# Column sums of squares one matmul group later, in all norms of a two-layer streaming encoder

## What was changed

The step `sq` is now ScalarE's alone, and the matmuls that add the columns are a step of their own, `sqm`, which stands about one matmul group behind it in the list. `fin` and the `sc` steps stand behind the last `sqm`, in most places one group later than before. The squares of the very first tile keep their order. The release of a square buffer and the start of `fin` now hang on `sqm`; no instruction is added or taken away.

```diff
--- before.py
+++ after.py
@@ -104,9 +104,11 @@
 def closing(nm, n):
 
     out = [[] for _ in range(n)]
-    out[1] = [("sq", nm, 6, 2), ("fin", nm)]
+    out[0] = [("sq", nm, 6, 2), ("sqm", nm, 4, 2)]
+    out[1] = [("sqm", nm, 6, 2)]
+    out[2] = [("fin", nm)]
     for c in range(8):
-        out[2 + c * (n - 2) // 8].append(("sc", nm, c))
+        out[3 + c * (n - 3) // 8].append(("sc", nm, c))
     return out
 
 
@@ -121,7 +123,7 @@
     def put(*some):
         for st in some:
             kind = st[0]
-            if kind == "sq":
+            if kind == "sqm":
                 if st[2] == 0:
                     bk.take("mb" if st[1][0] in ("lq", "lk") else "nb", ("norm", st[1]))
             elif kind in ("unit", "oc", "up", "down", "lat", "kr", "krj"):
@@ -142,8 +144,15 @@
     def squares(nm):
         return [("sq", nm, c, 2) for c in (0, 2, 4, 6)]
 
+    def sums(nm):
+        return [("sqm", nm, c, 2) for c in (0, 2, 4, 6)]
+
+    def scales(nm):
+        return [("sc", nm, c) for c in range(8)]
+
     def opened(nm):
-        return [("sq", nm, 6, 2), ("fin", nm)] + [("sc", nm, c) for c in range(8)]
+
+        return [[("sq", nm, 6, 2), ("sqm", nm, 4, 2)], [("sqm", nm, 6, 2)], [("fin", nm)] + scales(nm)]
 
     def out_tiles(which, tt, nm, beside=()):
         for oc in range(8):
@@ -151,6 +160,8 @@
             fill(beside, oc)
             if oc in (3, 5, 7):
                 put(("sq", nm, oc - 3, 2))
+            if oc in (5, 7):
+                put(("sqm", nm, oc - 5, 2))
 
 
     def unit(j, tt, beside=()):
@@ -160,14 +171,15 @@
         put(("conv", j, tt))
 
     def beside_units(nm):
-        q = squares(nm)
-        sc = [("sc", nm, c) for c in range(8)]
+        q, m, sc = squares(nm), sums(nm), scales(nm)
         if nm == ("n0", 1):
-            return [[], [[], [], q + [("fin", nm)]], [sc[0:2], sc[2:4], sc[4:6]], [sc[6:8]]]
-        return [[q[0:1], q[1:2], q[2:3]], [[q[3], ("fin", nm)], [], sc[0:4]], [[], [], sc[4:8]], []]
-
-    put(*squares(("n0", 0)), ("fin", ("n0", 0)))
-    put(*[("sc", ("n0", 0), c) for c in range(8)])
+            return [[], [[], q[0:2], q[2:4] + m[0:2]], [m[2:4], [("fin", nm)], sc[0:3]], [sc[3:6], sc[6:8]]]
+        return [[q[0:1], q[1:2] + m[0:1], q[2:3] + m[1:2]], [q[3:4] + m[2:3], m[3:4], [("fin", nm)]],
+                [sc[0:3], sc[3:6], sc[6:8]], []]
+
+    for a, b in zip(squares(("n0", 0)), sums(("n0", 0))):
+        put(a, b)
+    put(("fin", ("n0", 0)), *scales(("n0", 0)))
     for tt in range(3):
         f = beside_units(("n0", tt + 1))
         for j in range(4):
@@ -192,9 +204,14 @@
         fillers = []
         lag = []
 
-        def up(j, tt, after_first=(), downs=()):
-            put(("up", l, j, tt, 0), *after_first)
-            put(("up", l, j, tt, 1), ("taps", l, j, tt))
+        def up(j, tt, downs=()):
+            put(("up", l, j, tt, 0))
+            if opening:
+                put(*opening.pop(0))
+            put(("up", l, j, tt, 1))
+            if opening:
+                put(*opening.pop(0))
+            put(("taps", l, j, tt))
             while lag:
                 put(lag.pop(0))
             gate = ("gate", l, j, tt)
@@ -221,10 +238,11 @@
                     ds, todo = todo[:per], todo[per:]
                     if (j, tt) == (0, 0):
                         put(("edge", l))
-                        up(0, 0, opening)
+                        up(0, 0)
+                    else:
+                        up(j, tt, ds)
+                    if (j, tt) == (0, 1):
                         bk.resize("mb", 8)
-                    else:
-                        up(j, tt, (), ds)
                 if j + 3 < NHC:
                     put(("wup", l, j + 3))
             if 0 < gi < LASTG:
@@ -245,8 +263,9 @@
         put(("kr", tt))
         fill(beside, 5)
         q, k = ("lq", tt), ("lk", tt)
-        return [[("sq", q, 0, 2)], [("sq", q, 2, 1), ("fin", q), ("krj", tt)], [("sq", k, 0, 2), ("fin", k)],
-                [("sc", q, 0), ("sc", q, 1)], [("sc", q, 2), ("sc", k, 0)], [("sc", k, 1)]]
+        return [[("sq", q, 0, 2)], [("sq", q, 2, 1), ("sqm", q, 0, 2), ("krj", tt)],
+                [("sq", k, 0, 2), ("sqm", q, 2, 1)], [("fin", q), ("sqm", k, 0, 2)],
+                [("fin", k), ("sc", q, 0), ("sc", q, 1)], [("sc", q, 2), ("sc", k, 0), ("sc", k, 1)]]
 
     put(("sin",), ("wa", "uk"))
     out_tiles("down0", 0, ("n2", 0))
@@ -302,7 +321,8 @@
         out_tiles("down1", tt, ("n4", tt), closing(("n4", tt - 1), 8) if tt else ())
         if tt:
             put(("store", tt - 1))
-    put(*opened(("n4", 3)))
+    for some in opened(("n4", 3)):
+        put(*some)
     put(("last store",))
     return steps, bk
 
@@ -504,15 +524,15 @@
 
             for st in steps:
                 kind = st[0]
-                if kind == "sq":
+                if kind == "sqm":
                     _, nm, c0, n = st
                     product = ("norm", nm)
                     if c0 == 0:
                         pe.wait_ge(*cb_in.at("cb"))
                         bank_free(product)
-                    pe.wait_ge(*act_done.at(st))
+                    pe.wait_ge(*act_done.at(("sq",) + st[1:]))
                     for i in range(n):
-                        ins = q.matmul(bank(product), ones, sq_slot(st)[:, i * TT:(i + 1) * TT],
+                        ins = q.matmul(bank(product), ones, sq_slot(("sq",) + st[1:])[:, i * TT:(i + 1) * TT],
                                        start=(c0 + i == 0), stop=(c0 + i == N_CHUNKS.get(nm[0], 8) - 1))
                     ins.then_inc(*pe_done.up(st))
                 elif kind == "unit":
@@ -652,7 +672,7 @@
                 if kind == "sq":
                     _, nm, c0, n = st
                     if sq_no[st] >= 2:
-                        act.wait_ge(*pe_done.at(sq_of[sq_no[st] - 2]))
+                        act.wait_ge(*pe_done.at(("sqm",) + sq_of[sq_no[st] - 2][1:]))
                     for c in range(c0, c0 + n):
                         if nm[0] == "n0":
                             act.wait_ge(*(x_in[c // 2].at("x") if nm[1] == 0 else x_in[3 + nm[1]].at("x")))
@@ -668,7 +688,7 @@
                     nm = st[1]
                     last = [s_ for s_ in sq_no if s_[1] == nm][-1]
                     before = fin_before.get(st)
-                    act.wait_ge(*pe_done.at(last))
+                    act.wait_ge(*pe_done.at(("sqm",) + last[1:]))
                     act.wait_ge(*dve_done.at("eps"))
                     if before is not None:
                         act.wait_ge(*dve_done.at(("sc", before, N_CHUNKS.get(before[0], 8) - 1)))
```

## The program it belongs to

```python
D_MODEL = 1024; SEQ = 2048; Q_LORA = 384; KV_LORA = 256; D_FF = 2816; EPS = 1e-6

def rms_norm(x, g):
    y = x * lax.rsqrt(jnp.mean(x * x, axis=-1, keepdims=True) + EPS)
    return y * g

def conv_ffn(h, w_up, conv_w, conv_b, w_down):
    g, v = jnp.split(h @ w_up, 2, axis=-1)
    g = causal_dwconv(g, conv_w) + conv_b
    return (jax.nn.silu(g) * v) @ w_down

# layer 0
h = h + short_conv_mixer(rms_norm(h, attn_norm[0]), ...)
h = h + conv_ffn(rms_norm(h, ffn_norm[0]), ...)
# shared keys and values
hn = rms_norm(h, kv_in_norm)
c_kv = rms_norm(hn @ w_dkv, kv_latent_norm)
k_rope, k_nope, v = rope(hn @ w_kr, positions), c_kv @ w_uk, c_kv @ w_uv
# layer 1
c_q = rms_norm(rms_norm(h, attn_norm[1]) @ w_dq, q_latent_norm)
h = h + attention(c_q @ w_uq, k_nope, k_rope, v) @ w_o
h = h + conv_ffn(rms_norm(h, ffn_norm[1]), ...)
return rms_norm(h, final_norm)
```

## Where the time went without the edit

| | before |
|---|---|
| time, median of 3 runs | 1702.02 us (1698.14 to 1825.79) |
| time of the profiled execution | 1698.23 us |
| its span, slowest core | 1696.2 us |
| TensorE matmul busy | 1597.1 us (94%) |
| VectorE busy | 1191.0 us (70%) |
| ScalarE busy | 566.6 us (33%) |
| column-sum matmuls (L515) | 55.0 us, 178 recorded |
| granted TensorE clock, mean by core | 0.993 to 0.995 |

### One profiled run, no edit

The page is one execution under the profiler, slowest core; times in us unless marked ns, Lnnn a source line. Parts: engine busy times, 40 slices in busy tenths (PEclk is TensorE's granted clock), DMA queues, the critical chain, the costliest instruction groups (busy, mean ns, idle before and its releaser), DMA issues.

```text
span 1696.2 us, 22456 instructions; the slowest of 8 cores (1692.3 to 1696.2 us)
## 1 busy us (share of the span) xinstructions
PE 1597.1 (94%) x7551; PEld 733.1 (43%) x7704; DVE 1191.0 (70%) x1864; ACT 566.6 (33%) x1009; POOL 81.4 (5%) x112
## 2 busy tenths in 40 slices
PE   5899999999999999887899999999999999999996
PEld 2344444344444444333444444444444444444442
DVE  2876666777779977653866666655678777777767
ACT  3211133322222222444355555563332222222233
POOL 0000000302000000000000000010000000000000
PEclk9999999999999999999999999999999999999998
DMA  9622303222132312010000000050311131312104
GB/s 178 149 38 34 80 1 62 39 68 50 25 50 38 56 26 38 1 15 7 6 6 6 6 6 6 1 88 1 61 30 24 25 60 25 54 28 48 25 1 198
DMA packets 28302, 70.32 MB, mean 41 GB/s; under 512 B 1696, under 2 KB 2976, under 8 KB 27168
## 3 DMA queue, kind: packets, MB, share of 16 engines
q0 software_dynamic: 25024, 47.78, 17.8%
q1 hardware_dynamic: 3168, 21.11, 3.6%
HBM read 108.27 MB, written 8.39 MB: 69 GB/s over the span
## 4 chain that ended last, share of the span: by engine, by line
PE 84%; DVE 8%; issue 3%; ACT 3%; DMA 2%; DVEq 0%; ACTq 0%; another core or an unknown queue 0%; SPq 0%; POOLq 0%
PE ps L552 31%; PE ps L567 17%; PE ps L526 9%; PE ps L543 6%; PE ps L646 3%; PE ps L632 3%; PE ps L645 3%; PE ps L630 3%; PE ps L582 2%; PE ps L515 2%; PE ps L601 2%; DVE sb_sq L908 1%; DMA sb_h<-xT 1%; ACT sb_sq L666 1%; PE ps L619 1%
## 5 line engine op out<-in xcount | busy, mean ns | idle before, releaser
L552 PE MATMUL ps<-sb_A,sb_W 128*128 128x512 bf16 x2760 | 629.2, 379 | 6.8 <-DVE sb_B L837 2.8
L552 PEld LDWEIGHTS ps<-sb_A,sb_W 128*128 128x128 bf16 x2816 | 273.5, 98 | 342.0 <-issue 16.3
L567 PE MATMUL ps<-sb_B,sb_W 128*128 128x512 bf16 x1379 | 328.1, 379 | 5.5 <-DVE sb_B L837 4.0
L755 DVE TENSOR_TENSOR sb_h<-ps,sb_h 128x512 f32<-128x512 f32 x384 | 259.7, 688 | 69.9 <-PE ps L543 41.1
L697 ACT ACTIVATE sb_E<-sb_E,sb_cst 128x512 f32<-128x512 f32 x176 | 127.0, 722 | 424.1 <-DVE sb_E L829 424.1
L567 PEld LDWEIGHTS ps<-sb_B,sb_W 128*128 128x128 bf16 x1408 | 137.4, 98 | 171.1 <-issue 5.8
L823 DVE TENSOR_SCALAR sb_E<-sb_Dg,sb_cst 128x512 f32<-128x512 f32 x176 | 86.1, 489 | 155.7 <-ACT sb_Dg L693 155.5
L526 PE MATMUL ps<-sb_A,sb_W 128*128 128x512 bf16 x752 | 171.0, 386 | 11.1 <-DMA sb_W<-w_in 10.4
L693 ACT COPY sb_Dg<-ps 128x512 f32<-128x512 f32 x176 | 101.9, 579 | 175.6 <-PE ps L552 172.7
L719 ACT ACTIVATE sb_E<-ps 128x512 bf16<-128x512 f32 x192 | 114.5, 597 | 103.6 <-PE ps L632 102.4
L829 DVE SCALAR_TENSOR_TENSOR sb_E<-sb_Dg,sb_cst,sb_E 128x512 f32<-128x512 f32 x176 | 132.8, 754 | 18.7 <-DVE sb_E L826 0.5
(11 more groups left out here) (85 smaller groups left out, 1076.6 us busy)
## 6 DMA issues: line engine op xcount, KB each, us to landing
sb_W<-w_up POOLq DMA_DIRECT2D x44, 512.0 KB, 5.3
sb_W<-w_down POOLq DMA_DIRECT2D x10, 1024.0 KB, 10.7
sb_W<-w_in POOLq DMA_DIRECT2D x8, 768.0 KB, 9.0
sb_h<-xT SPq DMA_DIRECT2D x3, 2048.0 KB, 12.7
outT<-sb_h SPq DMA_DIRECT2D x3, 2048.0 KB, 7.1
sb_h<-xT SPq DMA_DIRECT2D x4, 512.0 KB, 8.6
sb_W<-w_out POOLq DMA_DIRECT2D x1, 2048.0 KB, 17.9
sb_W<-w_o POOLq DMA_DIRECT2D x8, 256.0 KB, 9.9
```

The source lines that it names most:

```text
L552: ins = q.matmul(bank(st), wv[:, k, half, :], As(k, tt), start=(k == 0), stop=(k == 7))
L567: ins = q.matmul(bank(st), dn_slot(gi)[:, j - GROUPS[gi][0], oc * 128:(oc + 1) * 128], ab(j, tt), start=((gi, j) == todo[0]), stop=((gi, j ...
L755: q.tensor_tensor(out=H(oc, tt), in0=bank(product), in1=H(oc, tt), op=ALU.add).then_inc(*dve_done.up(("read", product)))
```

## Timing with the edit

New time over old: 0.9882, so faster.

| | before | after |
|---|---|---|
| time, median | 1701.34 us (4 runs) | 1681.72 us (4 runs) |
| time after over before, 95% interval | | 0.9882 [0.985, 0.9913] |
| span of the profiled execution, slowest core | 1696.2 us | 1675.1 us |
| TensorE matmul busy | 1597.1 us (94%) | 1604.4 us (96%) |
| VectorE busy | 1191.0 us (70%) | 1187.6 us (71%) |

The kernel is 19.6 us faster by these medians. One run in each set of four was a slow one (1825.79 us before, 1892.96 us after), and the ratio leaves both out. The busy time of TensorE seems to rise only because the trace of the slowest core before lacked 153 matmul records (7551 against 7704): the cores with all records show 1603.2 to 1607.1 us before and 1602.5 to 1605.4 us after.

A forecast was written before the change was run, and what follows sets the result against it. TensorE was taken to bound the kernel, busy 1597.1 of 1696.2 us; about 19 and some 4 us of waits go, about 1.5 us of tail and another 1.5 us of new waits return: net about 20 us, 1683 us (1676 to 1696).

The forecast's parts named there:

- The main mechanism: Whole kernel: TensorE, working in order, stands before column-sum matmuls until ScalarE has squared their chunk; 29.7 us in 23 waits.
- The term for the stages around it: Last down projection of layer 0 and latent projections, 640 to 800 us: about 19 of 20.8 us of waits go.
- The term for the waits elsewhere: Outside 640 to 800 us: some 4 of the 8.9 us of TensorE's waits on squares go.
- The tail: Last tile: scalings start one group of 1.3 us later with VectorE already behind, lengthening the end by about 1.5 us.
- The reading beside the forecast: Last tile: VectorE is already 8 us behind, as TensorE ends at 1674.4 and the last addition at 1682.9 us.
- The term of about 1.5 us for new waits: Down stages: an addition and a scaling per group nearly fill VectorE, so another 1.5 us may come back as waits.
- the example given for it: After the last latent matmul at 758.36 us ScalarE copies the bank, squares for 1.07 us; TensorE goes on at 761.85.
- The strongest way to the other side: Output stages: later scalings put VectorE behind, sixteen tiles wait some 1.5 us again, costing 24 us; kernel about 1706 us.

## Review

### Why the prediction was right

The forecast was 1683 us, with 1676 to 1696 us as its range; 1681.72 us was measured, 19.6 us less than before where about 20 us had been forecast. The main mechanism held. That the total came so close is partly luck: the stages gained more than was forecast, and new waits took more, and the two errors nearly cancel.

- The main cause: TensorE, which is busy for 94% of the span, no longer stands before column sums whose squares aren't there yet, in the latent projections and the last tile of the down projection beside them. The stage from its first to its last matmul fell from 75.0 to 58.5 us, while TensorE's busy time in it stayed at 58.8 and 58.9 us. These 16.5 us are most of the gain. With the latents' norms alone changed the kernel took 1690.68 us (the kernel before took 1700.22 us beside it) and the stage was 12.0 us shorter; with all other norms changed and the latents' left as they were it took 1690.36 us and the stage was 4.9 us shorter.
- The term for the stages around it, about 19 of 20.8 us of waits from the last down projection of layer 0 to the latents, held as waits: 1.5 us of them were left. As time it was too small, for the two stretches they lie in became 22.3 us shorter. The stretch of FFN 0 and its down projection gave 5.8 us, more than the 3.2 us by which its waits on squares shrank (4.8 to 1.6 us). One part of this was in no term: before, seven of eight cores had TensorE at half clock for some 3 us after the wait of 3.5 us in the first tile of the down projection, and took 1.6 to 1.7 us longer than the eighth, which kept its clock; after the shorter wait of 1.6 us the clock stayed up on all eight. Another 0.4 us is two column-sum matmuls that now run behind the stretch. The last 0.7 us or so was not traced. That one group of 1.74 us covers nearly all of a wait of up to 3.5 us was not so: of that wait 1.6 us were left.
- The term for the waits elsewhere, some 4 us, came in at 3.2 us in the last down projection, of which 2.5 us are waits on squares and 0.4 us two column-sum matmuls that now run behind it. What the first stage gave (1.9 us in the mean) can't be told from the scatter of its weight loads.
- The tail was forecast to grow by about 1.5 us, since VectorE closes the last tile with its scalings one group later. This held: VectorE's last addition ended 1.25 us later against the last down matmul on every core; the whole tail grew by 0.9 us in the mean, with the scatter of what follows VectorE's last scaling in it. The reading beside the forecast was wrong, though: VectorE was not 8 us behind. 1674.4 us is where the chain of waits passes from TensorE to VectorE; TensorE's down matmuls ran on to 1681.9 us, and VectorE's last addition ended at 1682.9 us, 1 us behind them.
- The term of about 1.5 us for new waits was put in the wrong place and was too small. Nothing of the kind came in the down projections. TensorE instead caught up with the late scalings when each FFN opens: six waits of up to 0.3 us, 1.7 us per FFN, in total 3.4 us. With the closing of these two norms alone put back behind the first FFN group, both stretches returned to their old times (482.1 us against 483.9 us in the second) and the kernel took 1675.58 us. Another 1.6 us came back behind the latent stage: with the latents alone changed, that stretch grew in the same way, so it belongs to their later steps; which of these it is was not tried apart. New waits thus took about 5 us where 1.5 us had been forecast.
- One statement was wrong, though its price was right: that the waiting sum directly follows the group whose result it squares. In the example given for it, in the latent projections, the square didn't need that group. Its data had been ready since 756.98 us, and it started at 760.64 us, since it stood in ScalarE's list behind the copy of a group that it does not read. With ScalarE's squares alone moved ahead of those copies, and every sum, inverse norm and scaling left in place, the kernel took 1688.64 us against 1700.22 us and the stage shrank by 12.1 us. Holding the sums back hides ScalarE's delay; moving the squares up removes most of it. What that left, 6.5 us in 6 waits, came almost all from inverse norms that ScalarE still did right ahead of the square. In the down projection itself the longest wait was of another kind: there the square started 0.1 us after VectorE's addition, and VectorE was what came late.
- The strongest way to the other side, later scalings that make each output tile wait some 1.5 us again, didn't come about: the last down projection was 3.2 us shorter.

### What to carry to other kernels

When an engine waits for a short instruction of another, look at when the data of that instruction were ready, and what stood ahead of it in its own queue. If it was ready early, it can be moved up where it is made, or its consumer moved back where it is used; for the same norms moving the squares up took 12.1 us off the stage, and holding the sums and inverse norms back, as the change does, 16.5 us. Move only what waits: where the sums had not waited, as at the opening of the FFNs, moving the end of the norm (last sums, inverse norm and scalings) one group back cost 3.6 us, since TensorE then reached the fourth tile while VectorE was still scaling it.

### What the hardware showed that was not expected

A wait can cost more than its own length. Before, core 0, around the 3.5 us wait that ended at 691.8 us (window, PE busy, PEld, DVE, ACT and POOL busy, then the granted clock):

```profile
688.00:691.00 3.00, 0.32 (x2) 0.00 (x0) 2.97 (x4) 1.37 (x3) 0.00 (x0) 1.00 0.00 0
691.00:693.00 2.00, 1.18 (x3) 0.43 (x4) 0.72 (x2) 1.74 (x2) 0.00 (x0) 0.65 0.00 0
693.00:695.00 2.00, 2.00 (x6) 0.73 (x5) 0.00 (x0) 0.00 (x0) 0.00 (x0) 0.50 0.00 0
695.00:697.00 2.00, 2.00 (x10) 0.88 (x9) 1.03 (x2) 0.00 (x0) 0.00 (x0) 1.00 0.00 0
```

Between 693 and 695 us the granted clock is 0.50, the 1.2 GHz level, and it was partly lowered from 691 us on. This is the chain of core 0 there, first before and then after the change:

```profile
687.45 0.94 DVE sb_W L872
...
689.24 1.30 DVE sb_h L755 x2
...
690.62 1.06 ACT sb_sq L666
...
691.82 1.01 PE ps L515 x2
692.84 3.72 PE ps L567 x12
```

```profile
694.69 0.59 PE ps L535 x2
695.28 2.59 PE ps L587 x12
```

The twelve matmuls behind the sum took 3.72 us, and 2.59 us at a granted clock of 1.00. The rows also show what the wait was for: VectorE's two additions ended at 690.54 us, and the square followed at once. From 687 to 699 us the granted clock is 0.86 on seven cores, and 1.00 on core 6 with its equal wait of 3.51 us; core 6's stretch from the first down matmul to the latents took 400.6 us against 402.2 to 402.4 us on the others. After the change, with a wait of 1.5 to 1.6 us there, it is 1.00 on all. In the Trainium skill, TensorE: Matmul & The Clock Gate, Part 1 says that TensorE's clock passes a gate which halves it according to how busy the engine has been. These rows agree with that. The price of one and the same wait differs: with the squares moved up the wait of 3.5 us was still there, and on five of eight cores the stretch took 403.3 to 403.5 us, with a granted clock of 0.79 from 686 to 702 us, while the other three had 0.89 and 402.3 to 402.4 us. So a wait of 3.5 us cost nothing more, 1.6 to 1.7 us more or 2.7 to 2.8 us more; what decides between these, no run here shows.
